# Squares of x in a PSUM bank at the residuals, and another wait for GpSimd's low parts

## The edit

At the residuals of stages 0 to 10 but M2_STAGE (6), ScalarE writes the square of each tile of x to bank 7 in place of the SBUF tile sq, and VectorE adds it from there to acc. At the last tile ahead of a stage of IN_PARTS the sum too is written to bank 7, over the square, and acc_lo is made from it. GpSimd's wait for the units of BEHIND is for the low part gxl of tile m - 3 instead of the sum at that tile, at the same residuals.

```diff
-BEHIND = {residual_units(i)[0] + m: (i, m - 3) for i in range(12) if i != M2_STAGE
+SQUARES_IN_BANK = tuple(i for i in range(11) if i != M2_STAGE)
+
+
+BEHIND = {residual_units(i)[0] + m: ("gx" if i in SQUARES_IN_BANK else "acc", i, m - 3) for i in range(12) if i != M2_STAGE
           for m in range(X_EARLY + 1, KD if i == F_STAGE[5] else KD + 2)}
@@ scalar_program, residual
             act.wait_ge(*S.at("acc", i, m - 1))
-            act.activation(M.sq[:, :], seq(M.x, m), ACT.Square).then_inc(*S.tick("sq", i, m))
+            square = bank[7] if i in SQUARES_IN_BANK else M.sq
+            act.activation(square[:, :], seq(M.x, m), ACT.Square).then_inc(*S.tick("sq", i, m))
@@ vector_program, residual
             dve.wait_ge(*S.at("sq", i, m))
+            square = bank[7] if i in SQUARES_IN_BANK else M.sq
+            total = bank[7] if m == KD - 1 and i in SQUARES_IN_BANK and i + 1 in IN_PARTS else M.acc
             if m == KD - 1 and i + 1 in IN_PARTS:
-                dve.tensor_tensor(M.acc_hi[:, :], M.acc[:, :], M.sq[:, :], ALU.add).then_inc(*S.tick("acc_hi", i + 1))
-            dve.tensor_tensor(M.acc[:, :], M.acc[:, :], M.sq[:, :], ALU.add).then_inc(*S.tick("acc", i, m))
+                dve.tensor_tensor(M.acc_hi[:, :], M.acc[:, :], square[:, :], ALU.add).then_inc(*S.tick("acc_hi", i + 1))
+            dve.tensor_tensor(total[:, :], M.acc[:, :], square[:, :], ALU.add).then_inc(*S.tick("acc", i, m))
             if m == KD - 1 and i + 1 in IN_PARTS:
                 dve.wait_ge(*S.at("acc_hi", i + 1))
                 dve.wait_ge(*S.at("acc", i, m))
-                dve.tensor_tensor(M.acc_lo[:, :], M.acc[:, :], M.acc_hi[:, :].bitcast(F32), ALU.subtract).then_inc(
+                dve.tensor_tensor(M.acc_lo[:, :], total[:, :], M.acc_hi[:, :].bitcast(F32), ALU.subtract).then_inc(
                     *S.tick("acc_lo", i + 1))
@@ pool_program, lo
         if u in BEHIND:
-            pool.wait_ge(*S.at("acc", *BEHIND[u]))
+            pool.wait_ge(*S.at(*BEHIND[u]))
```

## What the kernel has to compute

```python
def _rmsnorm(x, g):
    y = x * lax.rsqrt(jnp.mean(x * x, axis=-1, keepdims=True) + EPS)
    return y * g

def _swiglu(x, w_gate, w_up, w_down):
    return (jax.nn.silu(x @ w_gate) * (x @ w_up)) @ w_down

x = x + MACARON * _swiglu(_rmsnorm(x, ffn1_norm), ...)   # FFN stages 0, 2, 3, 5 (and 8, 11 of the second block)
x = x + mixer(_rmsnorm(x, mix_norm)) @ w_out             # mixer stages 1, 4, 6, 9
x = x + mem_cross_attention(_rmsnorm(x, ...), mem, ...)  # attention stages 7, 10
```

## The kernel as it stood

| | before |
|---|---|
| time, median of 3 runs | 3125.13 us |
| time of the profiled execution | 3124.78 us |
| its span | 3123.5 us |
| TensorE matmul (PE) busy | 3087.4 us, 99% |
| VectorE (DVE) busy | 2206.1 us, 71% |
| ScalarE (ACT) busy | 1621.1 us, 52% |
| GpSimd (POOL) busy | 1653.5 us, 53% |
| DMA, mean over the span | 103 GB/s |
| granted TensorE clock | 0.998 of full speed |

### One profiled run, no edit

One profiled execution on the slowest core, in us unless ns is written; L12 is line 12 of the kernel. 1 busy time (PEld: TensorE's weight loads), 2 busy tenths in 40 slices (PEclk: granted clock), 3 DMA queues, 4 the chain that ended last, 5 costly groups with the idle time before them and its releaser, 6 DMA issues. The chain is left out here.

```text
span 3123.5 us, 52754 instructions
## 1 busy us (share of the span) xinstructions
PE 3087.4 (99%) x20424; PEld 2827.7 (91%) x20424; DVE 2206.1 (71%) x2975; ACT 1621.1 (52%) x2567; POOL 1653.5 (53%) x994
## 2 busy tenths in 40 slices
PE   9999999999999999999999999999999999999999
PEld 8999888899989998888999877889999788889998
DVE  8776467877678774577877578558785786488773
ACT  6555433555555554335555455555554575455553
POOL 5676433667657675434767433126676112257674
PEclk9999999999999999999999999999999999999999
DMA  4323322232323333322223222322233223323232
GB/s 143 115 102 116 120 75 80 96 110 108 122 81 109 109 118 102 110 81 81 106 109 112 95 92 81 122 91 100 101 122 109 91 95 123 106 88 109 109 110 80
DMA packets 93320, 322.61 MB, mean 103 GB/s; under 512 B 10512, under 2 KB 14992, under 8 KB 93072
## 3 DMA queue, kind: packets, MB, share of 16 engines
q1 hardware_dynamic: 87680, 312.07, 28.5%
q10 hardware_dynamic: 5392, 7.17, 0.7%
HBM read 316.05 MB, written 2.10 MB: 102 GB/s over the span
## 5 line engine op out<-in xcount | busy, mean ns | idle before, releaser
L3115 POOL TENSOR_TENSOR wlo<-raws,whi 128x1024 fp32r<-128x1024 f32 x369 | 895.5, 2431 | 1135.4 <-ACT whi L1215 803.1
L1215 ACT ACTIVATE whi<-raws 128x1024 fp32r<-128x1024 f32 x422 | 440.9, 1051 | 145.2 <-PE bank L502 57.2
L3123 POOL TENSOR_TENSOR f_s<-f_s,R 128x512 f32<-128x512 f32 x132 | 172.2, 1304 | 209.3 <-ACT f_s L1304 207.6
L637 PE MATMUL bank<-gxh,whi 128*128 128x256 f32 x1064 | 269.9, 284 | 7.7 <-ACT acc L1360 7.6
L638 PE MATMUL bank<-gxl,whi 128*128 128x256 f32 x1064 | 268.5, 283 | 0.0
L2213 DVE TENSOR_TENSOR wlo<-banks,whi 128x1024 fp32r<-128x1024 f32 (+1 forms) x166 | 197.0, 1186 | 67.4 <-ACT whi L1331 67.4
L637 PE MATMUL bank<-f_th,f_sh 128*128 128x256 f32 x944 | 237.5, 284 | 1.9 <-ACT sq L1360 1.9
L638 PE MATMUL bank<-f_tl,whi 128*128 128x256 f32 x944 | 236.7, 283 | 0.0
L637 PE MATMUL bank<-f_th,whi 128*128 128x256 f32 x944 | 236.7, 283 | 0.0
L638 PE MATMUL bank<-f_tl,f_sh 128*128 128x256 f32 x944 | 236.6, 283 | 0.0
L1331 ACT ACTIVATE whi<-banks 128x1024 fp32r<-128x1024 f32 (+1 forms) x166 | 165.3, 996 | 132.4 <-DVE banks L2206 131.9
(11 more groups left out here) (594 smaller groups left out, 9235.0 us busy)
## 6 DMA issues: line engine op xcount, KB each, us to landing
raws<-stream SPq DMA_DIRECT2D x588, 512.0 KB, 3.3
xa_mem<-memT ACTq DMA_DIRECT2D x2, 1024.0 KB, 6.2
m_dk<-decay ACTq DMA_DIRECT2D x2, 514.0 KB, 4.6
x<-xT ACTq DMA_DIRECT2D x4, 256.0 KB, 5.3
x<-xT SPq DMA_DIRECT2D x4, 256.0 KB, 6.7
outT<-x SPq DMA_DIRECT2D x2, 512.0 KB, 3.0
m_ct<-cos ACTq DMA_DIRECT2D x2, 256.0 KB, 2.7
m_sn<-sin ACTq DMA_DIRECT2D x2, 256.0 KB, 3.1
```

The source lines that it names most:

```text
L637: pe.matmul(out, seq(hi, k, P), moving[k][0], start=first and k == 0, stop=False, skip_group_check=n != 1)
L1215: act.activation(M.whi[r][:, :], M.raw[r][:, :], ACT.Copy).then_inc(*S.tick("hi", u))
L3115: pool.tensor_tensor(M.wlo[r][:, :], M.raw[r][:, :], M.whi[r][:, :].bitcast(F32), ALU.subtract).then_inc(*S.tick("lo", u))
L3123: pool.tensor_tensor(T["s"][:, :], T["s"][:, :], M.R[:, :], ALU.mult).then_inc(*S.tick("silu_scaled", f, m))
```

## On the chip

Faster: a run takes 0.59% less time than it did.

The changed kernel took 3106.78 us, the median of 4 runs (3106.6 to 3106.95); the kernel before took 3125.15 us in the 4 runs that go with it (3124.82 to 3126.79). The ratio is 0.9941, with a 95% interval of 0.993 to 0.9953: 18.4 us, or 0.6%, faster. The profiled execution took 3106.85 us, its span is 3105.6 us.

A forecast was written before the change was run, and what follows sets the result against it. TensorE, busy 99% of the span, was taken to bound the kernel, so only its waits could be won: 6.5 + 1.3 + 0.5, some 8 us, giving 3117.3 us, range 3113.5 to 3123.

The forecast's parts named there:

- its three terms: Gains in TensorE's waits: 6.5 us for snapshots, 1.3 us ahead of the sum's matmul, 0.5 us at transitions; some 8 us.
- this collision: At five residuals ahead of an FFN, VectorE's last addition and subtraction meet GpSimd's weight low parts; 4.2 us less with the bank.
- the chain to TensorE: After the sum, VectorE's turned parts, low parts, reciprocal, then gate, feed the first seven-product step; TensorE waits for late snapshots.
- Its 3 us: Estimate of how far the root can move, less than the chain, since the sum's matmul keeps its place in TensorE's order.
- 6.5 of the 8.4 us: Share counted as won of TensorE's waits for ScalarE's snapshots in the five FFNs other than the first.
- an operation with one operand in a bank is not held up: VectorE beside GpSimd: read from a residual addition of 0.69 us beside a 2.42 us tile; both long operations should fall likewise.
- the residuals other than the five: Residuals not ahead of one of the five FFNs: claimed to have no such long last operation.
- The second mis-sized term: Slow low parts of x end sooner through GpSimd's earlier start: 0.2 us at three transitions where TensorE waits, counted as 0.5.
- The 1.3 us ahead of the sum's matmul: TensorE stands about 0.26 us ahead of the sum's matmul, five times; 1.3 us in all counted as gain.
- The danger named: GpSimd's tiles, let go 0.7 us earlier, double low parts of x (0.75 to 1.5 us) at ten transitions: about 3132 us.

## Review

### Why the prediction was right in kind and wrong in size

The prediction was 3117.3 us, some 8 us less than before (its three terms add to 8.3, its figure stands 7.8 below), with a range from 3113.5 to 3123; the kernel took 3106.78 us, 18.4 us less.

The main cause: at the residuals ahead of FFNs 1 to 5, VectorE's last addition and the subtraction behind it, each with two operands in SBUF, stood behind GpSimd's low parts of weights (2.88 and 2.70 us in place of 0.69), the chain behind them came 4.2 us late, and TensorE lost 13.1 us in the seven-product steps and 1.75 us ahead of the matmul of the sum. With only the squares and sums moved to the bank the kernel was 14.9 us faster; with everything left in SBUF and GpSimd's low parts held back until the sum was made it was 16.8 us faster, so it is the collision and not the bank as such; with the change in place and VectorE made late by 3.6 us by five extra additions, 11.7 of the 18.4 us were lost again, 10.3 of them seen in the seven-product steps.

Foreseen rightly: the prediction named this collision, both durations, the five places and the chain to TensorE. Its 3 us for how far the reciprocal could move ahead of TensorE's work proved 3.5 us (ahead of FFN 4 it starts 4.76 us after the first of the sum's matmuls before, 1.29 us after it in the changed kernel). All the waits for snapshots in FFNs 1 to 5 went away, not the 6.5 of 8.4 us that were counted.

One of its readings proved less than it was taken to prove. That an operation with one operand in a bank is not held up was read from a residual addition that took 0.69 us beside a GpSimd tile; but that addition began 0.03 us ahead of the tile (2109.56 and 2109.59 us), and an addition with both operands in SBUF that began 0.08 us ahead of the next tile (2112.48 and 2112.56 us) took 0.68 us as well. The changed kernel shows it: its subtraction from the bank began 0.76 us after a GpSimd tile (2103.91 and 2103.15 us) and took 0.69 us. So that step was right, but its row could not have told. Nor is it so that the residuals other than the five have no such last sum: those ahead of the two mixers have one, but no GpSimd tile ran beside it, and its addition and subtraction took 0.69 us each before too.

The step that failed was the price: "I count 6.5 of the 8.4 us" took the idle time in TensorE's rows as the time that a wait costs, and then took a part off. The same waits cost 13.1 us from start to start of the matmuls. The idle time is counted from a matmul's modelled end, which lies 0.16 us after the start of the next one where nothing waits: a row with 0.66 us idle stood for 0.82 us and 0.07 us more at the matmul behind it, one with 1.04 us for 1.19 and 0.10 us. By these two rows the 13 waits of the five FFNs come to some 11.5 us, an estimate; of the rest, 1.2 us were lost further on in the same FFNs at matmuls whose rows show no idle time. The rows of TensorE's weight loads (PEld) would have told more. Before, total us, times, longest us:

```profile
PEld bank L637 <- ACT acc L1360: 10.3, 13, 1.3
...
PEld bank L637 <- ACT sq L1360: 2.4, 3, 0.8
```

After, there is only the first kind:

```profile
PEld bank L640 <- ACT acc L1364: 1.6, 2, 1.1
```

These fell by 11.1 us, where the matmuls' own rows fell by 8.3. The Trainium skill has it in "Perfetto Trace Analysis", section "Tensor Engine Instruction (MATMUL, LD_WEIGHTS)", that the profiler estimates a matmul's end from the instruction's size. The trace agrees: lengths of 0.28 us stand 0.12 us apart.

The second mis-sized term is the low parts of x (gxl) that TensorE waits for at the start of a stage, which end sooner when GpSimd starts sooner: 0.5 us were counted at three transitions, 2.5 us came, 2.2 us with GpSimd's new wait alone. The prediction took one tile's gain. In fact it adds up over tiles, since VectorE makes one after the other: ahead of FFN 1 three low parts took 1.35 us in place of 1.53, 1.52 and 1.50, 0.5 us in all, and TensorE's wait went from 1.2 to 0.7 us. Four transitions whose waits were too short for the list of waits gave 0.7 us of the 2.5.

The 1.3 us ahead of the sum's matmul proved 1.75. The danger named, more collisions with the low parts of x through GpSimd's earlier start, did not come: they were shorter at the transitions. How much the squares of the other tiles in the bank contribute was not tried apart; with GpSimd's old wait and all squares in the bank, the matmuls' starts gained 13.1 us in the seven-product steps, 1.7 us ahead of the sums' matmuls and no more than 0.2 us at the transitions.

### What to carry to other kernels

When an operation of VectorE with two SBUF operands takes several times its usual length beside GpSimd, follow it to the engine that sets the end: moving one operand to a PSUM bank, or holding GpSimd back until the short operation is through, gave the same 15 to 17 us here. Price a wait of TensorE by the starts of the matmuls around it, against the same matmuls where nothing waits; the idle column said 8.3 us where 13.1 were lost. Lateness isn't paid one for one: in FFN 4 the first 2 us of the sum's lateness cost 0.7 us, the next 2.2 us another 2.2.

### What the runs showed of the hardware that was not expected

A lead of hundredths of a microsecond was enough. With GpSimd's new wait alone, squares and sums left in SBUF, an addition that began 0.02 us ahead of GpSimd's tile took 0.68 us and GpSimd's two tiles took 5.72 us, against 4.78 us in the changed kernel; one that came 0.36 us after the tile began took 2.89 us. The Trainium skill, "SBUF — State Buffer", section "Who interferes with whom", has it that a VectorE instruction with two SBUF inputs contends with a GpSimd instruction that reads SBUF and that issue order decides who blocks; the traces agree, and 0.69 us for the same additions with one operand in the bank agrees with its line that such an instruction does not contend.

The end of the kernel moved by about 1 us for a reason that was not found: in the last products the granted clock differed from kernel to kernel. Busy time by stretch, last full 8 us of the products, of the changed kernel and then of the one with GpSimd's new wait alone; the column after the engines is the granted clock:

```profile
3093.00:3101.00 8.00, 6.23 (x43) 5.21 (x42) 5.11 (x16) 0.96 (x4) 0.00 (x0) 1.00 0.34 117
```

```profile
3101.00:3109.00 8.00, 6.29 (x33) 5.26 (x31) 4.99 (x16) 0.59 (x2) 0.00 (x0) 0.79 0.40 133
```

At the lower level (1.2 of 2.4 GHz) matmuls stood 0.21 us apart instead of 0.11 and the last stretch took 1.3 us more; what made it fall there was not tried. In the kernel before, the granted clock was 0.50 in the last 5.5 us, and the last four matmuls ran at the lower level; in the changed kernel it was 1.00 up to the last matmul. That is 0.7 of the 18 us between the two traces. Differences of 1 us between kernels are therefore not explained here.
